# Opening of a two-layer decoder: tokens modulated and projected in two halves, S5 phase table from sines

## The diff under test

The small vectors and the tokens move to ScalarE's DMA queue, in a new order: c, a_re, a_im, log_dt, the tokens x (1 MB), and then the five other rows; SyncE's queue begins with the weights. The four half blocks of conditioning come as shift and scale of the first 512 channels, then of the last 512; one half of the S5 weights (1 MB) is loaded between the two pairs. Tokens are modulated and projected to S5 for the first half of the channels before the second half is known, accumulating in PSUM. The third half block is multiplied on VectorE (`gemv`), not on TensorE. The doublings are gone: VectorE makes the argument n times angle, less whole turns, for a quarter of the table at a time (three passes over 128x1024), and ScalarE takes Sin, Abs and Sin of it (three passes over 128x1024); each quarter is released by itself.

```diff
-        HALVES = [(sec, half) for sec in (0, 1, 3, 4, 2, 5) for half in range(2)]
+        HALVES = [(0, 0), (1, 0), (0, 1), (1, 1)] + [(sec, half) for sec in (3, 4, 2, 5) for half in range(2)]
...
 # SyncE
-            small("c", A["c"])
-            small("a_re", flat(A["s5_a_re"]))
-            small("a_im", flat(A["s5_a_im"]))
-            sp.dma_start(bias_rows[0:BROWS, :], A["b_ada"].rearrange("l (k p) -> (l k) p", p=P)).then_inc(bias_in, 16)
-            for e in static_before[:n_first]:
+            for e in static_before[:2]:
                 load(e)
-            sp.dma_start(cst[:, P:C_COS], A["consts"][:, P:C_COS]).then_inc(tables_in, 16)
-            for e in static_before[n_first:]:
+            sp.dma_start(*s_pieces[0]).then_inc(s_first_in, 16)
+            for e in static_before[2:9]:
                 load(e)
...
 # TensorE
             tr(ps[7][:, 0:n_rows], vec_rows[0:n_rows, :]).then_inc(rows_done, 1)
...
-            keep_warm(16)
-            keep_warm(6, cols=96)
...
+            keep_warm(34)
...
             matvec(0, 4)
-            keep_warm(8)
-            matvec(1, 5)
-            columns_of(0, parts0[:, 0, :], 4, 0)
-            norm_first()
+            pe.wait_ge(s5_dt, 1)
+            s5_transposes(c_pad, 4)
+            keep_warm(4)
+            matvec(1, 7)
+            norm_first()
+            columns_of(0, parts0[:, 0, :], 4, 0)
...
+            columns_of(1, parts0[:, 1, :], 4, 8).then_inc(first_summed, 1)
+            s5_transposes(b_pad, 8)
...
+            for c in range(3):
+                s_proj(c, 0)
             matvec(3, 7)
+            s_proj(3, 0)
+            pe.wait_ge(ones_ready, 1)
+            pe.wait_ge(gemv_done, 1)
+            gemv_columns(2, 4, 4)
             columns_of(3, parts0[:, 3, :], 4, 12).then_inc(mod_summed, 1)
-
-            pe.wait_ge(part_ready, 4)
-            s5_transposes()
+            arrived(s_got)
             pe.wait_ge(uT_ready, 8)
...
-            s_proj(0)
-            s_proj(1)
-            s_proj(2, range(5))
+            for c in range(3):
+                s_proj(c, 1)
             drive(0)
-            s_proj(2, range(5, KD))
+            s_proj(3, 1)
+            pending[0] = True
             drive(1)
-            s_proj(3)
-            pending[0] = True
             drive(2)
...
 # ScalarE
             act.dma_start(ident, A["consts"][:, C_ID:C_ID + P]).then_inc(ident_in, 16)
+            small("c", A["c"])
+            small("a_re", flat(A["s5_a_re"]))
+            small("a_im", flat(A["s5_a_im"]))
+            act.dma_start(row_dt, A["s5_log_dt"]).then_inc(dt_in, 16)
+            act.dma_start(h[:, :, :], x_tok).then_inc(x_in, 16)
             small("g_mix", A["g_mix"].rearrange("l (o d) -> o (l d)", o=1))
             small("g_ffn", A["g_ffn"].rearrange("l (o d) -> o (l d)", o=1))
             small("g_kv", A["mla_g_kv"])
             small("d", A["s5_d"].rearrange("o g c -> o (g c)"))
             small("b_glu", A["s5_b_glu"])
-            act.dma_start(row_dt, A["s5_log_dt"]).then_inc(dt_in, 16)
-            act.dma_start(h[:, :, :], x_tok).then_inc(x_in, 16)
             act.dma_start(cst[:, C_COS:], A["consts"][:, C_COS:]).then_inc(consts_in, 16)
...
+            def table(q):
+
+                js = slice(q * J_TAB, (q + 1) * J_TAB)
+                act.wait_ge(table_arg, q + 1)
+                step(fn(phase[:, 1, js, :], phase[:, 0, js, :], ACT.Sin, scale=-2 * PI))
+                step.wait()
+                step(fn(phase[:, 0, js, :], phase[:, 0, js, :], ACT.Abs))
+                step.wait()
+                fn(phase[:, 0, js, :], phase[:, 0, js, :], ACT.Sin, scale=-2 * PI, bias=quarter[:, 0:1]).then_inc(phase_ready, 1)
...
+            norm_first_out(0)
+            for i, bank in enumerate((6, 5)):
+                turned_pad(s5_bT[:, i], bank, 3 + i)
+            for q in range(2):
+                table(q)
+            part_out(3, parts0[:, 3, :], 7)
+            norm_first_out(1)
...
 # VectorE
-            for n in range(3):
-                level(n)
...
-            for n in range(5, NLEV):
-                level(n)
-            level_tiles()
+            for q in range(2):
+                table_args(q)
+            for t in range(NT):
+                norm_scale(0, t, t + 1)
+            table_args(2)
+            columns_first(0)
+            norm_first_out(0)
+            for k in range(KD):
+                gemv(2, k)
+            table_args(3)
+            columns_first(1)
+            norm_first_out(1)
```

More of the change, by code:

```diff
@@ L61 @@
 OVER = P
-NLEV = 8
-J_TAB = 6
+NQ_TAB = 4
+J_TAB = NCH // NQ_TAB
 TWO_PI = (6.28125, 0.0019353071693331, 1.0253131677018246e-11)
@@ L169, in trunk @@
         eps = sb("eps", [P, 1])
+        quarter = sb("quarter", [P, 1])
         s5_d = sb("s5_d", [P, 4])
@@ L241, in trunk @@
         s5_small = W0.take(10)
-        powers = W0.take(NLEV, 2, NCH)
+        abar_cs = W0.take(2, NCH)
         WA = Region(ada, 6 * D)
@@ L254, in trunk @@
         parts_b = tmp_flat[:, 0:1024].rearrange("p (i n) -> p i n", i=2)
-        turn_big = ada[:, 0:2 * 4 * S].rearrange("p (a b) -> p a b", a=NCH)
         WU = Region(flat_uT, KD * S)
@@ L293, in trunk @@
         dt_ready = sem("dt_ready")
-        cs_ready = sem("cs_ready")
-        powers_ready = sem("powers_ready")
+        iota_in = sem("iota_in")
+        ones_ready = sem("ones_ready")
+        s_first_in = sem("s_first_in")
+        first_summed = sem("first_summed")
+        first_ready = sem("first_ready")
+        table_arg = sem("table_arg")
         f_ready = sem("f_ready")
         late_in = sem("late_in")
-        table_half = sem("table_half")
         down_rows = sem("down_rows")
@@ L469, in e_in_item @@
             return item(A["e_w_in"][0, :, i * 512:(i + 1) * 512], KD, 512, "weights")
-        HALVES = [(sec, half) for sec in (0, 1, 3, 4, 2, 5) for half in range(2)]
[L474 to L477, removed]
+        HALVES = [(0, 0), (1, 0), (0, 1), (1, 1)] + [(sec, half) for sec in (3, 4, 2, 5) for half in range(2)]
+        for i, (sec, half) in enumerate(HALVES[:4]):
+            ada_item(0, sec, half, "gemv" if i == 2 else "ada")
+        s_slot = n_item[0] % NS0
+        n_item[0] += 1
+        s_ap = block_ap(s_slot, KD, 512)
+        s_src = kp(A["e_w_in"][0, :, 3 * 512:4 * 512])
+        s_pieces = [(s_ap[:, 4 * j:4 * j + 4, :], s_src[:, 4 * j:4 * j + 4, :]) for j in range(2)]
+        s_got = push(s_slot, s_pieces[1:], "weights")
+        e_in = {i: e_in_item(i) for i in (0, 1, 2)}
         glu_w = item(A["s5_w_glu"][0], 4, 512, "weights")
@@ L585, in head_bank @@
             return ps[5][:, (pair % 2) * S:(pair % 2 + 1) * S] if cat0 else ps[4 + pair % 2]
-        GEMV = [4, 10, 11] + list(range(12, 22))
+        GEMV = [2, 4, 10, 11] + list(range(12, 22))
         MATVEC = [i for i in range(24) if i not in GEMV]
@@ L593, in gemv_part @@
                 return q_i.rearrange("p t h d -> p (t h d)")[:, (i - 20) * 512:(i - 19) * 512]
+            if i == 2:
+                return parts0[:, 2, :]
             return parts_b[:, 0, :] if i == 4 else parts1[:, i - 12 if i >= 12 else i - 4, :]
@@ L654, in load @@
                     sp.dma_start(dst, src).then_inc(fill[slot], 16)
[L656 to L661, removed]
-            small("c", A["c"])
-            small("a_re", flat(A["s5_a_re"]))
-            small("a_im", flat(A["s5_a_im"]))
-            sp.dma_start(bias_rows[0:BROWS, :], A["b_ada"].rearrange("l (k p) -> (l k) p", p=P)).then_inc(bias_in, 16)
-            for e in static_before[:n_first]:
-                load(e)
-            sp.dma_start(cst[:, P:C_COS], A["consts"][:, P:C_COS]).then_inc(tables_in, 16)
-            for e in static_before[n_first:]:
+            for e in static_before[:2]:
+                load(e)
+            sp.dma_start(*s_pieces[0]).then_inc(s_first_in, 16)
+            for e in static_before[2:9]:
+                load(e)
+            sp.dma_start(cst[:, C_TRI:C_IOTA], A["consts"][:, C_TRI:C_IOTA]).then_inc(tables_in, 16)
+            sp.dma_start(cst[:, C_IOTA + S:C_COS], A["consts"][:, C_IOTA + S:C_COS]).then_inc(tables_in, 16)
+            for e in static_before[9:]:
                 load(e)
@@ L775, in add @@
                 return step(nc.gpsimd.tensor_tensor(o, a, b, ALU.add))
[L777 to L787, removed]
             with nc.allow_non_contiguous_dma(reason="small parameters"):
@@ L793, in _ @@
                     pool.dma_start(b_in[:, i, :, :], A["s5_b_" + n].rearrange("o (j g) p c -> (g p) (o j) c", g=2)).then_inc(s5_in, 16)
+            with nc.allow_non_contiguous_dma(reason="small parameters"):
+                pool.dma_start(w_r[:, :, :], A["moe_w_router"][0].rearrange("(k p) e -> p k e", p=P)).then_inc(late_in, 16)
+                pool.dma_start(b_r[:, :], A["moe_b_router"].broadcast_to([P, E])).then_inc(late_in, 16)
+            pool.memset(ones, 1.0).then_inc(ones_ready, 1)
             step(pool.memset(b_pad, 0.0))
-            step(pool.memset(phase[:, 0, :, 0:1], 1.0))
```

(190 more changed lines are left out.)

27 lines of the change are left out of this document (removed).

## The computation

```python
c_act = jax.nn.silu(c)
mod = c_act @ w_ada[layer] + b_ada[layer]
sh_m, sc_m, gt_m, sh_f, sc_f, gt_f = jnp.split(mod, 6, axis=-1)
u = rms_norm(h, g_mix[layer]) * (1 + sc_m) + sh_m
proj = u @ w_in                                  # 1024 x 2048
q, k, v, s_in = jnp.split(proj, 4, axis=-1)      # s_in goes to the S5 part
# S5: x_t = abar * x_(t-1) + bbar * u_t, complex, 2048 states
abar = exp(a_re * dt) * (cos(a_im * dt) + 1j * sin(a_im * dt))
```

## Where the time went without the edit

| what | value |
|---|---|
| time, median of 3 (lowest to highest) | 1517.35 us (1517.11 to 1517.46) |
| profiled execution: its time, its span | 1518.09 us, 1516.3 us |
| PE busy | 1488.8 us, 98% of the span |
| DVE busy | 1301.3 us, 86% |
| ACT busy | 1027.4 us, 68% |
| POOL busy | 108.5 us, 7% |
| chain that ended last, by engine | PE 90%, DVE 6%, ACT 1%, DMA 1%, issue 1% |
| mean granted TensorE clock | 0.993 of full speed |

### Its profile

One profiled execution on the slowest core, in us unless ns is written; L12 is line 12 of the kernel. 1 busy time (PEld: TensorE's weight loads), 2 busy tenths in 40 slices (PEclk: granted clock), 3 DMA queues, 4 the chain that ended last, 5 costly groups with the idle time before them and its releaser, 6 DMA issues.

```text
span 1516.3 us, 21483 instructions
## 1 busy us (share of the span) xinstructions
PE 1488.8 (98%) x7173; PEld 1165.0 (77%) x7174; DVE 1301.3 (86%) x1830; ACT 1027.4 (68%) x1329; POOL 108.5 (7%) x107
## 2 busy tenths in 40 slices
PE   8999999999999999999999999999999999999998
PEld 5645478888895588888888888888888888888886
DVE  6997658886688479899999989989989989989997
ACT  3305353443556468888888888888888788888786
POOL 5251000000000000000001001001001001001000
PEclk9999999999999999999999999999999999999999
DMA  9734978874666099999999999999999999999980
GB/s 307 295 111 154 387 281 291 321 257 161 202 222 248 31 352 392 396 354 391 395 351 392 395 355 383 396 358 380 394 372 369 393 371 370 396 368 366 397 339 30
DMA packets 209810, 482.38 MB, mean 318 GB/s; under 512 B 8084, under 2 KB 14534, under 8 KB 209622
## 3 DMA queue, kind: packets, MB, share of 16 engines
q1 hardware_dynamic: 205888, 468.91, 83.9%
q0 software_dynamic: 3216, 11.57, 2.0%
q10 hardware_dynamic: 646, 1.16, 0.3%
HBM read 473.74 MB, written 7.86 MB: 318 GB/s over the span
## 4 chain that ended last, share of the span: by engine, by line
PE 90%; DVE 6%; ACT 1%; DMA 1%; issue 1%; POOL 0%; ACTq 0%; DVEq 0%; POOLq 0%
PE ps L879 25%; PE ps L881 25%; PE ps L880 25%; PE ps L885 3%; PE ps L1074 3%; PE ps L1438 2%; PE ps L1199 2%; DMA ring<-in_e_w_out 1%; PE ps L1105 1%; PE ps L1056 1%; PE ps L1092 1%; DVE work L2380 1%; PE ps L904 0%; PE ps L1169 0%; PE ps L1006 0%
## 5 line engine op out<-in xcount | busy, mean ns | idle before, releaser
L1758 ACT ACTIVATE w_hi<-ring 128x1024 fp32r<-128x1024 f32 (+2 forms) x572 | 595.7, 1049 | 210.2 <-PE ps L881 203.8
L2134 DVE TENSOR_TENSOR w_lo<-ring,w_hi 128x1024 fp32r<-128x1024 f32 (+2 forms) x572 | 669.6, 1200 | 68.4 <-ACT w_hi L1758 54.2
L879 PE MATMUL ps<-w_hi,e_hi 128*128 128x512 f32 x896 | 355.5, 397 | 0.4 <-DVE w_lo L2134 0.3
L881 PE MATMUL ps<-w_hi,e_lo 128*128 128x512 f32 x896 | 349.6, 390 | 0.0
L880 PE MATMUL ps<-w_lo,e_hi 128*128 128x512 f32 x896 | 348.8, 389 | 0.0
L2134 DVE TENSOR_TENSOR w_lo<-ring_more,w_hi 128x1024 fp32r<-128x1024 f32 x192 | 231.7, 1223 | 15.5 <-ACT w_hi L1758 6.3
L1758 ACT ACTIVATE w_hi<-ring_more 128x1024 fp32r<-128x1024 f32 x192 | 202.7, 1060 | 47.4 <-PE ps L881 47.4
L881 PEld LDWEIGHTS ps<-w_hi,e_lo 128*128 128x128 f32 x896 | 168.2, 188 | 36.2
L879 PEld LDWEIGHTS ps<-w_hi,e_hi 128*128 128x128 f32 x896 | 168.3, 188 | 35.0 <-DVE w_lo L2134 1.6
L880 PEld LDWEIGHTS ps<-w_lo,e_hi 128*128 128x128 f32 x896 | 168.5, 188 | 32.9
L879 PE MATMUL ps<-w_hi,eT_hi 128*128 128x512 f32 x448 | 176.0, 393 | 0.0
(11 more groups left out here) (325 smaller groups left out, 1599.4 us busy)
## 6 DMA issues: line engine op xcount, KB each, us to landing
ring<-in_moe_w_gate SPq DMA_DIRECT2D x96, 1024.0 KB, 7.4
ring<-in_moe_w_up SPq DMA_DIRECT2D x80, 1024.0 KB, 7.8
ring<-in_moe_w_down SPq DMA_DIRECT2D x64, 1024.0 KB, 7.7
ring<-in_w_ada SPq DMA_DIRECT2D x24, 2048.0 KB, 12.2
ring_more<-in_moe_w_down SPq DMA_DIRECT2D x48, 1024.0 KB, 7.8
ring_more<-in_moe_w_up SPq DMA_DIRECT2D x32, 1024.0 KB, 8.1
ring_more<-in_moe_w_gate SPq DMA_DIRECT2D x16, 1024.0 KB, 7.5
ring<-in_ff_w_gate SPq DMA_DIRECT2D x5, 2048.0 KB, 7.8
```

What stands on the lines that cost most here:

```text
L879: mm(o, xh, wh, start=start, stop=False)
L881: return mm(o, xl, wh, start=False, stop=stop)
L1758: fn(w, src, ACT.Copy).then_inc(hi_ready, 1)
L2134: V.tensor_tensor(w_lo[0:n, c, 0:f], src, w_hi[0:n, c, 0:f].bitcast(F32), ALU.subtract).then_inc(lo_ready, 1)
```

## Expected

Conditioning weights and VectorE's doublings bound the opening, then TensorE is the chain. Saving 7 from 1517.35 gave 1510.3 us; a later transpose of the small vectors made 1512.5 likeliest, range 1509 to 1518.8.

## Measured

The edit hardly moved the run time (+0.39%).

| | before | after |
|---|---|---|
| time, median (lowest to highest) | 1517.46 us (1516.96 to 1519.96), 7 runs | 1524.17 us (1522.01 to 1529.86), 7 runs |
| ratio to before, 95% interval | | 1.0039 [1.0027, 1.0052], 4.1 to 7.9 us slower |
| profiled execution: its time, its span | 1518.09 us, 1516.3 us | 1524.17 us, 1522.4 us |
| q, k and v begin | 60.8 us | 66.8 us |
| mean granted TensorE clock | 0.993 | 0.987 |

What follows compares the result with a forecast made beforehand.

Steps and rivals of the forecast that it cites:

- The transpose may slip to 18 or 19 us: Opening: five rows queue behind the tokens, so the small-vector transpose, at 8.9 us before, may come as late as 18 or 19.
- The likeliest slip is to 14 us or less, since the tokens are issued earlier: Opening: with the transpose at 14 us, q, k and v begin at 56.7, 4.1 us sooner; likeliest case a little better.
- The forecast's own slow case: Rows land at 20 us, two activation-table loads of about 1.3 us stand in ScalarE's chain: 1521 us; chance of slower 0.12.
- q, k and v begin 42.7 us after the transpose: Opening: start of q, k and v estimated at 42.7 us plus the transpose's time, not below 53.7; at 18 no gain.
- about 1 us later than before, as forecast: Conditioning weights: last half block arrives about 1 us later, as 1 MB now precedes it and the queue starts 1.7 us sooner.
- Half of the S5 products leave the path, 7.1 us: TensorE before q, k and v: half of the 64 S5 matmuls leave the path, at 0.222 us each, saving 7.1 us.
- A change of the opening reaches the end: After the opening: the later 15.4 us DMA wait moves along, so an earlier q, k and v start reaches the end.
- The doublings' end and the table passes: VectorE doublings held modulation until about 41 us; now three passes of up to 1.23 us and two ScalarE table quarters precede second modulation.
- Full tokens were forecast near 43 us: Opening: fully modulated tokens, after the second modulation, would again be ready near 43 us.

## Review

### Why the prediction was wrong

The forecast was 1512.5 us, between 1509 and 1518.8; measured were 1524.17. The main cause of the loss is the new start of the two DMA queues. The rows of c, a_re and a_im and the bias rows left SyncE's queue, so its weights start 1.76 us sooner; on ScalarE's queue, where the tokens and five rows already were, the tokens went ahead of these rows. This moves the transpose of the small vectors from 8.9 to 17.7 us, and with it all that follows. Two runs show it from both sides: with both queues put back as before, the changed kernel lost nothing (0.9988 of the time before, interval 0.9975 to 1.0001, q, k and v at 60.1 us instead of 66.8); with only the queues changed, the kernel before became 0.61 to 0.97% slower, 1528.92 against 1517.94 us, and q, k and v began at 69.3 instead of 60.8.

From the transpose to q, k and v it took 51.9 us before and 49.1 after. So the new work won 2.8 us there, the transpose lost 8.8, and q, k and v came 6.0 us later. The forecast had both terms wrong.

- *The transpose may slip to 18 or 19 us.* Right in kind and size: 17.70. The reason given, tokens ahead of the rows, was only part of it. Tokens ahead with weights starting at 2.5 us: transpose at 10.3. Weights at 0.73 us and all rows on one queue, tokens behind: 13.8. Both: 17.7 in the changed kernel, 17.2 in the old one. The 13.8 also hold a longer list on one queue, since the last row is issued at 5.1 us instead of 2.95; how much of the 4.9 us over 8.9 is that, and how much the weights, was not separated. The Trainium skill, "DMA: Bandwidth & Descriptors", section "Issuing engines are not separate DMA queues", says that transfers started by different engines run on the same 16 DMA engines and interleave; the trace agrees, as the tokens took 6.0 us to land ahead of the weights and 13.7 among them.
- *The likeliest slip is to 14 us or less, since the tokens are issued earlier.* This is the first step that failed. They were issued 0.12 us earlier (3.50 against 3.62) and the weights 1.76 us earlier (0.73 against 2.49), and the five rows came after both. The later bound was the likelier one. The forecast's own slow case, rows at 20 us and a time of 1521, had the cause right and its price too low.
- *q, k and v begin 42.7 us after the transpose.* This is the second step, and the larger one: it was 49.1 us, in the changed kernel and with the tokens moved behind the rows. By the forecast's own rule, 42.7 + 17.7 gives 60.4, no change; the 6.4 us on top are about the whole loss. I had put VectorE and ScalarE on this path and named no work of TensorE on it. In the trace it is TensorE's own queue, in program order: 34 warm-up products (10.88 us, at half clock at first), two half blocks, 24 projection products (7.1 us), only then the last half block of conditioning at 48.3. Its weights had landed at 37.3, about 1 us later than before, as forecast, and stood ready for 11 us. TensorE kept busy while the rows were late did not help: it ran the warm-up products at full clock, then waited 2.44 us for VectorE's norm, and q, k and v began at 66.8 again. Both engines hang on the transpose.
- *Half of the S5 products leave the path, 7.1 us.* They did: from the first product with full tokens (all channels modulated) to q, k and v it took 17.6 us before and 11.0 after. But on TensorE they went in ahead of the last half block. With the queues put back, that block was multiplied 5.1 us later than in the kernel before (41.5 against 36.4), and the gain was 0.7 us. With TensorE also kept busy, the 24 products took 5.45 instead of 8.07 us, the block came at 38.9, and the gain was 3.4 us at q, k and v and 0.08 to 0.42% of the time. So, of the 7.1 us, with only the queues put back 0.7 arrived at q, k and v; 2.6 went to the clock in TensorE's pauses; 2.6 went to the block's later place even at full clock (38.9 against 36.4), of which 1.8 is the later landing of its weights (38.2 against 36.3), with the 1 MB of S5 weights now ahead of them. The remaining 1.2 went to the steps behind the block, where the clock still fell: 24 products took 7.01 us there.
- *A change of the opening reaches the end.* Right for the kernel after: 5.97 us at q, k and v, 5.96 at the long DMA wait 90 us later, and 6.1 at the end of the span. A gain of 3.4 us was lost again in one execution, as the last section shows.
- *The doublings' end and the table passes.* The doublings left the path as forecast. With the queues put back, VectorE was done with the last arguments at 41.7 us and then waited 5.8 us for TensorE, so the table passes were not the limit there. Full tokens were forecast near 43 us; the projection with them began at 49.0 there, and at 46.4 with TensorE also kept busy.

### What to carry to other kernels

A transfer of a few KB that many engines wait for is better issued ahead of the bulk transfers of all queues, not only of its own: here weights that start 1.8 us sooner on one queue, and 1 MB ahead of five rows on the other, together cost 8.8 us at the transpose. When work is pulled ahead of a late operand, look at what stands behind it in program order on the same engine; here the work pulled forward held up the operand's own step. A pause won on TensorE is worth only what is left after the clock has fallen in it, so compare durations of the same instruction in both traces.

### What the runs showed of the hardware

TensorE's granted clock fell to half speed (1.2 GHz) around short pauses. In the changed kernel it was 1.00 up to 41.2 us and 0.50 from 43 to 45, behind 16 one-column products, 8 transposes and a gap of 0.57 us; 24 projection products then took 7.13 us (8.07 with the queues put back, 5.45 at full clock with fill-in products). The kernel before, with gaps of up to 1.1 us between 25 and 61 us, stayed at 1.00 throughout its opening.

The same fall, later in the program and in work that no kernel changed, goes with the spread between single executions of one kernel. The changed kernel with both queues put back and TensorE kept busy ran from 1512.03 us (mean granted clock 0.995) to 1519.91 us (0.989). Its profiled execution, of 1519.13 us, was still 3.4 us ahead of the kernel before at 476 us and level with it at 487. The windows view (stretch, length, PE busy, granted clock, DMA share, GB/s) and one group of 16 products of this stretch show why, in the kernel before and then in that kernel:

```profile
480.00:500.00 20.00, 19.42 (x162) 0.94 0.83 305
484.17 1.92 PE L904 MATMUL ps<-ring,c_col 128*32 128x512 f32 x16
```

```profile
480.00:500.00 20.00, 19.41 (x138) 0.84 0.66 236
481.91 3.64 PE L893 MATMUL ps<-ring,c_col 128*32 128x512 f32 x16
```

The same 16 products took 3.64 instead of 1.92 us. In both kernels TensorE had waited 1.8 us shortly before, at 477.0 and 473.6 us; why the slow stretch then lasted longer in one execution is not shown.

VectorE's passes took longer while GpSimd worked. In VectorE's timeline of the kernel after, the same pass over 128x1024 took 1.00 us beside GpSimd and 0.70 us alone:

```profile
26.91 1.00 DVE L2283 TENSOR_SCALAR phase_buf<-phase_buf 128x1024 f32<-128x1024 f32 x1
...
36.89 0.70 DVE L2283 TENSOR_SCALAR phase_buf<-phase_buf 128x1024 f32<-128x1024 f32 x1
```

The Trainium skill, "GPSIMD Engine Reference", section "Specifications", says that GpSimd shares its SBUF interfaces with VectorE. The trace agrees with these two durations, though no run changed only GpSimd's work.
